# One loop for all units of an expert: zero products open the accumulators, and the combine moves up by two weight pieces

## The diff under test

TensorE's code for an expert had unit 0 written out ahead of the loop, since its first down product had to open the accumulators (`start=True`). Now products of a 1x128 and a 1x512 view of zeros open them, one for each bank (two for an expert with one block of tokens, four with two), and the loop runs over units 0 to 5. The up products of unit 0 move from `begin` to `rest`. TensorE combines the expert before between the gate and the up products of unit 0, where it did so after both. The wait for `added` moves from the first down product to the zero products. On VectorE `add_up` moves ahead of the split of piece 5 and of the hidden rows of unit 0; the one-hot matrices are still made behind these hidden rows.

```diff
+            nc.gpsimd.memset(zeros[:].bitcast(F32), 0.0).then_inc(sem("zeros_set"), 1)
...
# VectorE, begin
-                swiglu(i * STEPS + FFN_STEPS, i, expert_pieces(make_low, i, SPLIT), ORDER, MOE0, UNITS, blocks,
-                       range(1))
+                walk = expert_pieces(make_low, i, SPLIT)
+                if i >= 1:
+                    walk.upto(MOE0 + FIRST_UP + 2)
+                    add_up(i - 1)
+                swiglu(i * STEPS + FFN_STEPS, i, walk, ORDER, MOE0, UNITS, blocks, range(1))
...
                 by_blocks(dve, i + 1, begin)
-                add_up(i)
                 weighted_one_hots(i + 1)
...
# TensorE, begin
                 for k in range(2):
                     up_half(range(blocks), token_block, MOE0 + k, k, i)
-                for k in range(2):
-                    up_half([2 + b for b in range(blocks)], token_block, MOE0 + 2 + k, k, i)
# TensorE, rest
-                next_gate_and_down(0, MOE0 + 4, True)
-                with pe.Fori(1, UNITS - 1) as j:
-                    for k in range(2):
-                        up_half(downs, token_block, j * per_unit + MOE0 + 2 + k, k, i, MOE0 + 2 + k)
-                    next_gate_and_down(j, j * per_unit + MOE0 + 4, False)
+                for k in range(2):
+                    up_half(ups, token_block, MOE0 + 2 + k, k, i)
+                pe.wait_ge(sem("added"), i * 4 + 4)
+                for b in range(blocks):
+                    for half in range(2):
+                        mm(ps[:, 4 + 2 * b + half, :], zeros[:].broadcast_to([1, P]), zeros[:].broadcast_to([1, BK]),
+                           start=True, stop=False)
+                with pe.Fori(0, UNITS - 1) as j:
+                    n, at = j * per_unit + MOE0 + 4, MOE0 + 4
+                    pe.wait_ge(sem("gate_ready"), after(base, j, blocks - 1, blocks))
+                    up_half(gates, token_block, n, 0, i, at)
+                    turn_hidden(base, j, blocks)
+                    up_half(gates, token_block, n + 1, 1, i, at + 1)
+                    pe.wait_ge(sem("hidT_ready"), after(base, j, blocks - 1, blocks))
+                    for k in range(2):
+                        down_half(n + 2 + k, k, blocks, False, False, i, at + 2 + k)
+                    for k in range(2):
+                        up_half(ups, token_block, n + 4 + k, k, i, at + 4 + k)
```

More of the change, by code:

```diff
@@ L157, in trunk @@
         halves = sb("halves", [P, 4])
+        zeros = sb("zeros", [1, 1], F32R)
         wr = sb("wr", [P, KT, E])
@@ L1508, in begin @@
                     up_half(range(blocks), token_block, MOE0 + k, k, i)
-                for k in range(2):
-                    up_half([2 + b for b in range(blocks)], token_block, MOE0 + 2 + k, k, i)
             def rest(i, blocks, last=False):
                 base, per_unit = i * STEPS + FFN_STEPS, len(ORDER[4:10])
-                gates, downs = range(blocks), [2 + b for b in range(blocks)]
-                def gate_done(j):
+                gates, ups = range(blocks), [2 + b for b in range(blocks)]
+                for k in range(2):
[7 more added lines that the diff above has]
+                    n, at = j * per_unit + MOE0 + 4, MOE0 + 4
                     pe.wait_ge(sem("gate_ready"), after(base, j, blocks - 1, blocks))
-                def next_gate_and_down(j, n, first):
-                    at = MOE0 + 4
-                    gate_done(j)
                     up_half(gates, token_block, n, 0, i, at)
@@ L1528, in next_gate_and_down @@
                     pe.wait_ge(sem("hidT_ready"), after(base, j, blocks - 1, blocks))
-                    if first:
-                        pe.wait_ge(sem("added"), i * 4 + 4)
                     for k in range(2):
-                        down_half(n + 2 + k, k, blocks, first and k == 0, False, i, at + 2 + k)
-                next_gate_and_down(0, MOE0 + 4, True)
-                with pe.Fori(1, UNITS - 1) as j:
+                        down_half(n + 2 + k, k, blocks, False, False, i, at + 2 + k)
                     for k in range(2):
-                        up_half(downs, token_block, j * per_unit + MOE0 + 2 + k, k, i, MOE0 + 2 + k)
-                    next_gate_and_down(j, j * per_unit + MOE0 + 4, False)
+                        up_half(ups, token_block, n + 4 + k, k, i, at + 4 + k)
                 end = MOE0 + PER_EXPERT
-                for k in range(2):
-                    up_half(downs, token_block, end - 4 + k, k, i)
-                gate_done(UNITS - 1)
+                pe.wait_ge(sem("gate_ready"), after(base, UNITS - 1, blocks - 1, blocks))
                 if not last:
@@ L1567, in combine @@
                     last.then_inc(sem("combined"), 1)
+            pe.wait_ge(sem("zeros_set"), 1)
             pe.wait_ge(sem("routed"), 1)
```

## What the kernel has to compute

```python
def moe_swiglu(h, w_router, b_router, w1, w3, w2):          # h: (1, 256, 1024)
    logits = jnp.dot(t, w_router).astype(jnp.float32) + b_router
    top_v, top_e = lax.top_k(logits, 2)
    top_w = jax.nn.softmax(top_v, axis=-1)
    ...
    def expert_block(args):
        xb, e = args
        return jnp.dot(jax.nn.silu(jnp.dot(xb, w1[e])) * jnp.dot(xb, w3[e]), w2[e])
    yb = lax.map(expert_block, (xin, blk_e)).reshape(total, D)
    out = jnp.zeros((N + 1, D), t.dtype).at[row_tok].add(yb * row_w[:, None])
```

## Where the time went without the edit

| what | us |
| --- | --- |
| median of 3 runs (lowest, highest) | 1726.61 (1723.92, 1727.05) |
| the profiled execution's own time | 1731.92 |
| span of its profile | 1729.8 |
| TensorE busy in the span | 1585.3 (92%) |
| VectorE busy | 1215.1 (70%) |
| ScalarE busy | 972.4 (56%) |
| one 128x2048 split piece, ScalarE / VectorE | 1.916 / 2.291 |
| one 128x512 operation of VectorE on the hidden rows | 0.68 |
| share of the chain that ended last: TensorE / VectorE / ScalarE / issue | 87% / 9% / 2% / 2% |

### Profiler output for the unedited kernel

How to read it: one execution, slowest core, us unless ns; L and a number is a source line. 1 busy time by engine, 2 the same in 40 slices (tenths; PEclk the granted TensorE clock), 3 DMA queues, 4 the chain that set the end, 5 groups by cost and what they waited for, 6 DMA issues and landing times.

```text
span 1729.8 us, 20718 instructions
## 1 busy us (share of the span) xinstructions
PE 1585.3 (92%) x7978; PEld 1300.1 (75%) x7979; DVE 1215.1 (70%) x963; ACT 972.4 (56%) x781; POOL 12.5 (1%) x52
## 2 busy tenths in 40 slices
PE   1689799979886999998999999999999998999996
PEld 1468688868776888887788788787887886887884
DVE  8974554455545345444887888888888887788885
ACT  5354534444542433434677677676776775676773
POOL 2000000000000000000000000000000000000000
PEclk9989899999895999999999999999999999999998
DMA  4229355544421365554899999999998998899990
GB/s 119 57 80 340 129 176 194 195 158 161 133 73 60 128 192 192 189 186 154 314 372 336 332 373 328 344 371 326 336 379 323 338 379 305 297 369 329 345 379 28
DMA packets 189490, 424.61 MB, mean 245 GB/s; under 512 B 14016, under 2 KB 19264, under 8 KB 189248
## 3 DMA queue, kind: packets, MB, share of 16 engines
q1 hardware_dynamic: 188688, 420.94, 69.1%
q0 software_dynamic: 720, 2.62, 0.4%
HBM read 418.82 MB, written 1.05 MB: 243 GB/s over the span
## 4 chain that ended last, share of the span: by engine, by line
PE 87%; DVE 9%; ACT 2%; issue 2%; POOL 0%; DVEq 0%; ACTq 0%; POOLq 0%
PE ps L1210 26%; PE ps L1212 26%; PE ps L1211 26%; PE ps L1240 2%; PE ps L1486 2%; PE ps L1565 2%; PE ps L1348 1%; DVE s_ca L887 1%; DVE s_ca L885 1%; DVE s_wint L886 1%; DVE xn L999 1%; DVE x L1001 1%; DVE low L939 1%; ACT xn L486 0%; PE ps L1337 0%
## 5 line engine op out<-in xcount | busy, mean ns | idle before, releaser
L939 DVE TENSOR_TENSOR low<-raw,high 128x2048 fp32r<-128x2048 f32 x393 | 897.4, 2291 | 353.3 <-ACT high L509 352.8
L509 ACT ACTIVATE high<-raw 128x2048 fp32r<-128x2048 f32 x393 | 752.2, 1916 | 346.9 <-PE ps L1212 332.8
L1210 PE MATMUL ps<-high,xT_hi 128*128 128x512 f32 x1376 | 547.5, 398 | 28.9 <-issue 18.2
L1212 PE MATMUL ps<-high,xT_lo 128*128 128x512 f32 x1376 | 540.2, 393 | 0.0
L1211 PE MATMUL ps<-low,xT_hi 128*128 128x512 f32 x1376 | 539.7, 392 | 0.0
L1210 PEld LDWEIGHTS ps<-high,xT_hi 128*128 128x128 f32 x1376 | 261.2, 190 | 88.3 <-issue 23.6
L1212 PEld LDWEIGHTS ps<-high,xT_lo 128*128 128x128 f32 x1376 | 260.7, 189 | 55.5
L1211 PEld LDWEIGHTS ps<-low,xT_hi 128*128 128x128 f32 x1376 | 261.3, 190 | 52.7 <-issue 0.2
L1210 PE MATMUL ps<-high,hidT_hi 128*128 128x512 f32 x592 | 232.3, 392 | 2.6 <-DVE hidT_lo L957 2.6
L1212 PE MATMUL ps<-high,hidT_lo 128*128 128x512 f32 x592 | 231.3, 391 | 0.0
L1211 PE MATMUL ps<-low,hidT_hi 128*128 128x512 f32 x592 | 231.3, 391 | 0.0
(11 more groups left out here) (279 smaller groups left out, 781.4 us busy)
## 6 DMA issues: line engine op xcount, KB each, us to landing
raw<-in_moe_w SPq DMA_DIRECT2D x336, 1024.0 KB, 5.5
raw<-in_ffn_w SPq DMA_DIRECT2D x31, 1024.0 KB, 5.1
raw<-in_s_w_glu SPq DMA_DIRECT2D x8, 1024.0 KB, 10.7
raw<-in_w_kv SPq DMA_DIRECT2D x8, 1024.0 KB, 5.0
raw<-in_w_q SPq DMA_DIRECT2D x4, 1024.0 KB, 5.4
raw<-in_w_o SPq DMA_DIRECT2D x4, 1024.0 KB, 5.1
s_bc<-in_bc SPq DMA_DIRECT2D x1, 2048.0 KB, 11.0
raw<-in_ffn_w SPq DMA_DIRECT2D x4, 512.0 KB, 4.5
```

The costliest lines, as they stand in the source:

```text
L509: nc.scalar.activation(high[:, n % SPLIT, :], raw[:, n % RING, :], ACT.Copy)\
L939: TT(low[:, n % SPLIT, :], raw[:, n % RING, :], high[:, n % SPLIT, :].bitcast(F32), ALU.subtract)\
L1210: mm(out, left[0], right[0], start=first, stop=False)
L1212: return mm(out, left[1], right[0], start=False, stop=last)
```

## Measured

The edit saved 0.62% of the run time.

The changed kernel takes 1720.12 us (median of 17 runs, 1718.42 to 1721.22); 17 runs of the kernel before, on the same chips, have a median of 1732.09 us (1723.92 to 1737.24). The ratio is 0.9938, 95% interval [0.9924, 0.9952]: 0.6% faster. The spread is as telling as the median: 13.3 us before, 2.8 us after.

A forecast was written before the change was run, and what follows sets the result against it. TensorE was taken as the bound, busy 125.70 of 127.30 us in one expert. Zero products (+4 us) and waits for low hidden rows (+3.5) made +7.5; with half the wait possibly hidden, the forecast was 1732 us, between 1722 and 1739.

The forecast's parts named there:

- The gap stays, since the combine still stands ahead of the jump: Behind the combine, after the jump ending the expert loop: TensorE's idle gap, 1.06 us as a rule, was expected to stay.
- The 7.29 us gap: TensorE's idle gap behind one combine, counted as a single exception to the usual 1.06 us, with no data waited for.
- A zero product costs as much as any product of 512 columns, 0.22 us: On TensorE's path: 18 zero products over eight experts at about 0.22 us each, +4 us.
- The low hidden rows come 0.5 us late in seven experts: TensorE waits for VectorE's low hidden rows in unit 1, about 0.5 us in each of seven experts, +3.5 us.
- `add_up` fits under the gap and the up products: VectorE's additions, moved earlier, were expected to hide under TensorE's gap behind the combine and the up products, adding no term.
- The way to the other side that was named: TensorE's shorter program shortens the instruction supply gaps by some 10 us in all, to about 1722 us; chance of faster 0.17.

## Looking back

### Why the prediction was wrong

**The main cause.** The kernel became faster because TensorE's loop over the experts no longer has instructions read in again in each pass. In the profile before, two packets of 16 KB on the instruction queue fall in each expert's stretch, a third once, and behind the combine TensorE idles for 1.12, 1.06, 1.30, 1.37 and 7.29 us in five passages, waiting for nothing that the profile shows; each time it starts again 3.6 to 3.9 us after the start of the last packet. After the change neither is there. That this alone makes the gain is shown by the kernel before with 112 never executed instructions ahead of its unchanged loop, which moves the loop by 117 instructions: 1719.28 us against 1727.74 beside it (ratio 0.9942 [0.9923, 0.9961]), as much as the change brought (0.9938), with packets and gaps gone alike. As far as these runs show, the shorter loop and its earlier start would each have been enough: with the loop turned but the combine in its old place (about 1,266 instructions from the old start) and with unit 0 written out again but the combine in its new place (about 1,725 instructions, starting some 140 earlier) there are no such packets and gaps in experts 1 to 6. The zero products and the turned loop cost 0.70 us per expert beside the shifted kernel. What makes up for a part of this is the passage from expert 0 to expert 1: TensorE has a gap of 2.14 us there in the changed kernel and of 6.12 us in the shifted one (one profile each).

**"The gap stays, since the combine still stands ahead of the jump": this step failed.** It took the gap for a fixed price of the jump at the end of the loop. The changed kernel makes the same jump with no gap. The profile before had the hint, which the prediction does not use: in a view of the transfers by stretch the instruction queue moves two packets in every pass of a loop whose code had already run. The Trainium skill, page "Runtime: NRT & Kernel Launch", section "Instruction fetch mechanics", says that TensorE's store holds 128 KiB and is refilled in blocks of 16 KiB (256 instructions), and that a jump to a block that isn't held waits for a transfer. The packets agree in size: 46 of them are 0.75 MB, 16 KB each. The same section says that the store "is only 2 cache lines" and speaks of a "2-page window" for jumps. For TensorE the traces here do not bear that out: the changed kernel makes seven passes of a loop of about 1,265 instructions and has no such packet in experts 1 to 6. The measurement decides.

**The 7.29 us gap was taken as a single event of no weight.** It is the same reload with one packet more. It costs more than it shows: behind it the real products run at steps of 0.43 us instead of 0.23, and the window 1471 to 1475 us has a mean granted clock of 0.59 of 2.4 GHz, so most of it ran at the lower level, 1.2 GHz. That expert lasted 134.87 us where its neighbours took 127.5. Products behind gaps of 1.1 to 1.4 us kept the full clock. In the profile before:

```profile
1471.79 0.63 PE L1211 MATMUL ps<-low,xT_hi 128*128 128x512 f32 x1
1472.22 0.63 PE L1212 MATMUL ps<-high,xT_lo 128*128 128x512 f32 x1
...
1475.03 0.39 PE L1211 MATMUL ps<-low,xT_hi 128*128 128x512 f32 x1
```

Such gaps also fit the spread of the kernel before, 1723.92 to 1737.24 us in 17 runs, where the changed kernel spreads by 2.8 us; only profiled runs could show them, so this part is argued. The three runs that I started from had a median of 1726.61 us, 5.5 us below that of 17.

**"A zero product costs as much as any product of 512 columns, 0.22 us": mis-sized.** A pair of them adds 0.72 us between its neighbours, not 0.44. An expert lasts 126.84 us with them, and 126.14 us in the kernel before with the loop shifted: 0.70 us, close to 5 us over seven experts (an estimate), where the prediction had +4 for all eight.

**"The low hidden rows come 0.5 us late in seven experts": this wait did not come, though it was close.** The prediction had VectorE finish them 7.0 us after the end of the up products, and TensorE want them after 6.4. In the changed kernel the up products end at 1078.82 us, VectorE ends these rows at 1085.01, 6.2 us later, and TensorE starts on them at 1085.43, 6.6 us later. So VectorE was sized 0.8 us too slow, and TensorE 0.2 us too early, as its two zero products were taken for 0.44 us. VectorE's timeline after the change:

```profile
1082.13 2.28 DVE L941 TENSOR_TENSOR low<-raw,high 128x2048 fp32r<-128x2048 f32 x1
1084.33 0.68 DVE L959 TENSOR_TENSOR hidT_lo<-ps,hidT_hi 128x512 fp32r<-128x512 f32 x1
```

With unit 0 written out again and no zero products, TensorE does wait 0.39 to 0.42 us for these rows in experts 1 to 6, and an expert lasts 126.6 us: the 0.72 us of the zero products take the place of the wait.

**"`add_up` fits under the gap and the up products": right.** The zero products wait for it nowhere. With the combine and `add_up` in their old places they wait 1.75 us per expert, and the kernel takes 1742.29 us.

**The way to the other side that was named, a shorter program with less waiting for instructions, about 1722 us, is what happened.** It was given a chance of 0.17. The size given, some 10 us in all, fits too. The reason given fits only in part: the loop of the kernel before, not shortened but shifted, gained as much. The time came out 1.9 us below the range's lower end of 1722, and nearly 12 below the point forecast.

**What stays open** is the exact rule. Loops of about 1,725 and 1,731 instructions in another place ran without rereading in their later passes; 1,722 in the first place did not. A store with eight fixed places of 256 instructions, which reads the next block ahead, foretold the effect of the first shift and failed on the second: a loop of 1,731 instructions shifted by some 130, so that it starts within some 10 instructions of where the loop of the kernel before does, had no rereading in experts 1 to 6, but a gap of 5.61 us on its first passage, and took 1727.06 us. Untested is whether the blocks that TensorE enters count, and not those that the loop spans: the unused products inside the loop stand in a branch that experts 1 to 6, with one block of tokens each, never enter.

### What to carry to other kernels

When an engine idles behind the jump of a long loop and the profile names no releaser, count the packets on the instruction queue in one pass: packets in every pass mean that parts of the loop are read in again, and then the time can depend on the loop's length and place, as it did here, besides what it computes. Before crediting a change that shortens or moves the code, shift the old loop by some never executed instructions: here this alone gave 0.58%. A cost on the path that stands ahead of a wait can take the place of the wait: the two are not added.

### What the runs showed that I had not expected

- Code that is never executed can make a kernel faster: 112 such instructions ahead of the loop, 0.9942 [0.9923, 0.9961].
- A loop of about 1,265 to 1,731 instructions of TensorE, with branches in it, ran without any instruction packet of queue 8 in its later passes in all seven other kernels measured (two of them had some in expert 1); in the kernel before it had two per pass.
- A wait of 1.75 us was followed by some 3 us of products at steps of 0.43 us instead of 0.23. The window from 1092 to 1110 us behind such a wait has a mean granted clock of 0.92. Behind the gaps of 1.06 to 1.37 us in the kernel before this was not seen, but neither was it behind the gap of 2.14 us at 806.84 us in the changed kernel (807 to 820 us at a mean clock of 1.00), so the length of the gap does not decide it alone. An expert with a wait of 1.75 us lasted 3.3 us longer than the same expert without it (130.19 against 126.84 us).
